# A hybrid layer's expert stage: six heads' queries computed between the experts, and a first gather from one rank

## The chip, the cores and the metric

The kernel runs on the 8 cores of one Trainium2 chip, each of which computes 128 of the 1,024 tokens and shares nothing with the others. The metric is the device time of the slowest core, in microseconds (us). Each core has TensorE (PE in the profile, with its weight loads as PEld), VectorE (DVE), ScalarE (ACT), GpSimd (POOL) and SyncE (SP), and 16 DMA engines that serve its queues. All data is fp32.

## The reference

One layer: attention and a Mamba-2 branch, merged; then PEER, a retrieval of experts; then a gated embedding. Only PEER matters here:

```python
q = (h @ w_q).reshape(b, L, 8, 2, 128)                 # 8 heads, 2 halves
s = jnp.einsum('bshkd,hknd->bshkn', q, sub_keys)       # 128 keys per half
s_top, i_top = lax.top_k(s, 16)
cand = s_top[..., 0, :, None] + s_top[..., 1, None, :] # 16 x 16 sums
sc, pos = lax.top_k(cand, 16)
i1 = take(i_top[..., 0, :], pos // 16); i2 = take(i_top[..., 1, :], pos % 16)
idx, gate = i1 * 128 + i2, softmax(sc)
u, v = u_tab[idx], v_tab[idx]                          # rows of 1,024 each
act = gelu(einsum('thkd,td->thk', u, h)) * gate
out = einsum('thk,thkd->td', act, v)
```

Each token needs 8 x 16 = 128 experts, each with a row of `u` and one of `v`, 8 KB together.

## The kernel before

Two phases (`prefix`, `mix`) end with the residual `x1` at about 502 us of the profile; `peer_phase` is the rest, and each engine's program in it is written out by hand with semaphores.

Line numbers are those of the listing. A **slot** is one expert of each of the 128 tokens; there are 128, sixteen to a head, in order of rank. POOL (L1607 to L1622) issues one indirect DMA per slot: 128 rows of 8 KB, 1.05 MB, into one of the 8 places of `rows` (`RING`). A place is free once the slot eight before has been used by DVE (`dotted`) and by PE (`multiplied`).

Slots are used in **rounds** (L1551): 30 rounds of four slots, then 8 of one. In a round DVE forms the dot of each slot's `u` with `h` (L1841, which waits for the slot's DMA); ACT applies gelu to the round's dots (L1738); DVE multiplies by the gate (`weigh`, L1847); ACT makes a 128 x 128 diagonal per slot (L1743); PE multiplies each diagonal by the slot's `v` into `expert_acc` (L1678), two halves of 512 columns, four records in the trace. On the first round of a head ACT also computes the softmax's exponentials (L1735), and loads the table for them and then that for gelu.

Ahead of the experts PE computes, for all 8 heads in turn, `queries` (L1640, 16 matmuls) and `scores` (L1659, 2 matmuls); ACT copies each out (L1720, L1724). **Routing** a head is three steps on DVE: `best_keys` (top 16 of 128 keys, twice), `best_pairs` (16 x 16 sums and their top 16) and `find_experts` (indices back to table rows, through `find`). Heads 0 and 1 are routed ahead of the first dot; head 0's ranks 0 to 7 are found first, so that POOL can begin (`routed`, L1610). Head `h + 2` is routed in rounds 0, 1 and 2 of head `h` (L1875).

SP loads two 2 MB chunks of the last gate's weights within the phase (L1596): the first once the queries of head 1 are done, the second once those of head 3 are. The weights are split into high and low parts by ACT and DVE in eight pieces (`PIECES`, L1550), one at the end of each of rounds 8 to 15. PE computes `embed` (4 matmuls of 512 columns) before slot 16.

Of the kernel before, what the change touches and what calls it, by code (L numbers as in the profile page):

```python
# [22 lines left out]
ALU = mybir.AluOpType  # L23
AX = mybir.AxisListType
# [1506 lines left out]
def peer_phase(nc, a, const, stream, gate_acc, experts, x1, x_t, x_parts, x2, out_dram, stored):  # L1531
# [3 lines left out]
    with ctx:  # L1535
# [13 lines left out]

        PIECES = {8 + n: divmod(n, 4) for n in range(8)}  # L1550
        ROUNDS = [range(n, n + QUAD) for n in range(0, SLOTS - ALONE, QUAD)] + [range(n, n + 1) for n in range(SLOTS - ALONE, SLOTS)]  # L1551

        rows = sb("rows", [P, RING, 2 * D])
# [4 lines left out]
        best = sb("best", [P, 2, TOP])  # L1558
        index, index_f = sb("index", [P, 2, TOP], U32), sb("index_f", [P, 2, TOP])
        pair, hit = sb("pair", [P, TOP, TOP]), sb("hit", [P, 2, TOP, TOP])  # L1560
        total = sb("total", [P, PEER_HEADS, TOP])
# [44 lines left out]
        @block.gpsimd  # L1606
        def _(pool):  # L1607
            for slot in range(SLOTS):
                r = slot % RING
                if slot == 0:  # L1610

                    pool.wait_ge(routed, 1)
# [12 lines left out]
        def _(pe):  # L1625
# [81 lines left out]
        def _(act):  # L1707
# [7 lines left out]
            act.activation(root[:, 0:1], inverse[:, 0:1], ACT.Sqrt).then_inc(rooted, 1)  # L1715
            for head in range(PEER_HEADS):
                act.wait_ge(queried, head + 1)
                if head >= 2:
                    act.wait_ge(scored, head - 1)
                act.activation(query[:, head % 2, :, :], query_acc[:, head % 2, :, :], ACT.Copy).then_inc(query_kept, 1)  # L1720
                act.wait_ge(scored, head + 1)
                if head == 0:
                    act.wait_ge(root_ready, 1)
                act.activation(score[:, head, :, :], score_acc[:, head % 2, :, :], ACT.Copy,  # L1724
                               scale=root[:, 0:1]).then_inc(score_kept, 1)
            for n, slots in enumerate(ROUNDS):
                first, end = slots[0], slots[-1] + 1
# [42 lines left out]
        def _(dve):  # L1770
# [11 lines left out]

            def search_next(*searches):

                link(*(dve.match_replace(values, best16[:, 0:8], values, LOWEST) for values, best16, _ in searches))
                link(*(dve.max(best16[:, 8:16], values) for values, best16, _ in searches))
# [22 lines left out]
            def find_experts(head):  # L1809
                find(head, TOP // 2 if head == 0 else 0, TOP)  # L1810
                dve.tensor_scalar(neg_top[:, head:head + 1], total[:, head, 0:1], -1.0, None, ALU.mult).then_inc(topped, 1)

            def find(head, at, end):

                ranks, shape = slice(at, end), [P, 2, end - at, TOP]
                link(dve.tensor_scalar(part[:, 0, ranks], place[:, ranks], 4, None, ALU.logical_shift_right),
                     dve.tensor_scalar(part[:, 1, ranks], place[:, ranks], TOP - 1, None, ALU.bitwise_and))
                link(dve.tensor_copy(part_f[:, :, ranks], part[:, :, ranks]))

                link(dve.tensor_tensor(hit[:, :, ranks, :], experts.count[:].unsqueeze(1).unsqueeze(1).to_broadcast(shape),  # L1820
                                       part_f[:, :, ranks].unsqueeze(3).to_broadcast(shape), ALU.is_equal))
# [6 lines left out]
                dve.wait_ge(routed, head + 2 if end == TOP else 1)  # L1828

# [32 lines left out]
            for n, slots in enumerate(ROUNDS):  # L1862
# [6 lines left out]
                if n in PIECES:  # L1869
# [178 lines left out]
```

## Time and profile before

| | |
|---|---|
| Median of 3 runs | 976.5 us (974.82 to 977.5) |
| The profiled execution's own time | 977.95 us |
| Its span, core 0, the slowest | 976.4 us |
| Spans of cores 1 to 7 | 971.8, 957.2, 967.3, 961.3, 952.7, 953.2, 962.0 us |
| Busy on core 0: PE, DVE, ACT, POOL | 82%, 59%, 31%, 21% of the span |
| Experts' matmuls, 512 records | 270.6 us busy, 133.4 us idle before them |
| Dots, 128 | 154.7 us busy, 135.3 us idle before them |
| Gathers, 128 | 12.3 us (median) from issue to landing |
| A chunk of weights | 2048 KB |

The span is from the first to the last instruction of one execution; all times inside it are of that execution. Busy shares are means over the whole span. "DMA share" is the mean busy share of the core's 16 DMA engines in a stretch. A chain of waits is followed back from the last instruction to what released each step. "issue" is time in which an engine waited for nothing that the profile shows.

### The profile page before, as it was taken

The numbers are of one execution on the slowest core, as the hardware profiler recorded it, in microseconds if no ns is written. First come the engines' busy times: TensorE is split into PE (matmuls) and PEld (weight loads), VectorE is DVE, ScalarE is ACT, GpSimd is POOL, SyncE is SP. The second block draws the span as 40 slices with busy tenths as digits, with TensorE's granted clock in tenths as the row PEclk, the third lists the DMA queues.
The fourth block names the chain that finished last, engine by engine and source line by source line (L and its number), as shares of the span: only waits on it lengthen the run. The fifth ranks groups of instructions, "written<-read, shape, count | busy, mean of one in ns | idle before, by whom it ended". The sixth has DMA issues, their size and how long they took to land. (4 is left out here: it accounts for less than half of the span.)

```text
span 976.4 us, 10144 instructions; the slowest of 8 cores (952.7 to 976.4 us)
## 1 busy us (share of the span) xinstructions
PE 796.8 (82%) x3084; PEld 516.4 (53%) x3084; DVE 572.5 (59%) x997; ACT 302.1 (31%) x497; POOL 203.4 (21%) x176
## 2 busy tenths in 40 slices
PE   7998899999999988989987767566767666676676
PEld 5757788888888745656777523222322222232224
DVE  4476756675765635758848454647566656544343
ACT  5244332312313144787611212121222111111123
POOL 6623200000000000000003033334343323333330
PEclk7999999999999999999999879889798879788899
DMA  8502211101100669856998699999999999999990
GB/s 220 149 26 70 90 36 44 44 22 44 32 13 1 191 234 291 304 197 232 322 344 262 260 305 333 317 317 314 332 331 328 319 330 325 324 333 314 310 331 23
DMA packets 29542, 210.17 MB, mean 215 GB/s; under 512 B 4240, under 2 KB 4592, under 8 KB 9648
## 3 DMA queue, kind: packets, MB, share of 16 engines
q0 software_dynamic: 19264, 136.34, 42.9%
q1 hardware_dynamic: 10224, 73.18, 22.7%
q8 instruction: 26, 0.43, 0.2%
q14 instruction: 28, 0.23, 0.1%
HBM read 208.96 MB, written 0.54 MB: 215 GB/s over the span
## 5 line engine op out<-in xcount | busy, mean ns | idle before, releaser
L1678 PE MATMUL peer_expert_acc<-peer_rows,peer_diagonal 128*128 128x512 f32 x512 | 270.6, 688 | 133.4 <-ACT peer_diagonal L1743 128.8
L1620 POOL DMA_INDIRECT peer_rows<-in_peer_uv,peer_expert x128 | 150.2, 1174 | 686.1 <-DVE peer_expert L1826 415.8
L1678 PEld LDWEIGHTS peer_expert_acc<-peer_rows,peer_diagonal 128*128 128x128 f32 x512 | 110.4, 222 | 292.9 <-issue 292.9
L1841 DVE SCALAR_TENSOR_TENSOR peer_rows<-peer_rows,peer_h 128x1024 f32<-128x1024 f32 x128 | 154.7, 1225 | 135.3 <-DMA peer_rows<-in_peer_uv,peer_expert 133.1
L360 PE MATMUL banks<-split_input,prefix_w_hi 128*128 128x512 f32 x320 | 92.8, 413 | 6.6 <-DVE split_input L702 5.3
L360 PE MATMUL prefix_odd_banks<-split_input,prefix_w_hi 128*128 128x512 f32 x320 | 91.5, 408 | 0.0
L1738 ACT ACTIVATE peer_hidden<-peer_hidden 128x4 f32<-128x4 f32 (+1 forms) x38 | 7.8, 205 | 242.9 <-DVE peer_rows L1841 242.8
L751 DVE SCALAR_TENSOR_TENSOR prefix_conv<-prefix_padded,prefix_taps,prefix_conv 128x1024 f32<-128x1024 f32 x60 | 77.1, 1285 | 6.4 <-DVE prefix_padded_c L731 0.4
L360 PEld LDWEIGHTS banks<-split_input,prefix_w_hi 128*128 128x128 f32 x320 | 61.1, 193 | 24.6 <-issue 10.6
L360 PEld LDWEIGHTS prefix_odd_banks<-split_input,prefix_w_hi 128*128 128x128 f32 x320 | 60.5, 190 | 17.1 <-issue 3.3
L360 PE MATMUL banks<-split_input,prefix_w_lo 128*128 128x512 f32 x160 | 51.6, 404 | 0.0
L360 PE MATMUL prefix_odd_banks<-split_input,prefix_w_lo 128*128 128x512 f32 x160 | 50.4, 395 | 0.0
L1743 ACT ACTIVATE peer_diagonal<-const_identity,peer_active 128x128 f32<-128x128 f32 x128 | 41.5, 390 | 15.7 <-DVE peer_active L1847 15.3
L588 ACT ACTIVATE prefix_w_hi<-prefix_w_raw 128x1024 fp32r<-128x1024 f32 x20 | 21.1, 1055 | 70.4 <-PE prefix_odd_banks L360 37.4
L1074 PE MATMUL banks<-stream,halo_h 128*128 128x512 f32 x80 | 36.9, 617 | 3.5 <-ACT mix_v L1228 3.5
L1429 DVE TENSOR_TENSOR split_input<-stream,mix_high 128x2048 fp32r<-128x2048 f32 x16 | 36.2, 2286 | 6.0 <-ACT mix_high L1280 6.0
L695 DVE TENSOR_TENSOR prefix_w_lo<-prefix_w_raw,prefix_w_hi 128x1024 fp32r<-128x1024 f32 x20 | 27.6, 1380 | 14.8 <-ACT prefix_w_hi L588 11.9
L360 PEld LDWEIGHTS banks<-split_input,prefix_w_lo 128*128 128x128 f32 x160 | 30.9, 193 | 7.6
L360 PEld LDWEIGHTS prefix_odd_banks<-split_input,prefix_w_lo 128*128 128x128 f32 x160 | 30.2, 189 | 7.4
L1648 PE MATMUL peer_query_acc<-x_t,stream 128*128 128x128 f32 x256 | 32.4, 288 | 2.0 <-PEq L60 2.0
L1280 ACT ACTIVATE mix_high<-stream 128x2048 fp32r<-128x2048 f32 x16 | 29.8, 1911 | 13.4 <-DMA stream<-in_w_stream 7.3
L1648 PEld LDWEIGHTS peer_query_acc<-x_t,stream 128*128 128x128 f32 x256 | 31.7, 205 | 2.2 <-issue 2.2
(330 smaller groups left out, 1068.8 us busy)
## 6 DMA issues: line engine op xcount, KB each, us to landing
stream<-in_w_stream SPq DMA_DIRECT2D x25, 2048.0 KB, 13.2
prefix_w_raw<-in_w_xbc SPq DMA_DIRECT2D x24, 512.0 KB, 3.4
prefix_staging<-in_x_t SPq DMA_DIRECT2D x8, 512.0 KB, 7.0
peer_rows<-in_peer_uv,peer_expert POOLq DMA_INDIRECT x128, 12.3
prefix_b_nat<-scratch_rel_row POOLq DMA_DIRECT2D x1, 1536.0 KB, 11.0
experts_keys<-in_peer_keys SPq DMA_DIRECT2D x1, 1024.0 KB, 12.7
halo_h<-in_w_ple SPq DMA_DIRECT2D x1, 1024.0 KB, 13.0
experts_gain_row<-in_ffn_gain_row SPq DMA_DIRECT2D x1, 512.0 KB, 13.6
```

The source lines that it names most:

```text
L360: mm = pe.matmul(bank(n)[:, half * HALF:(half + 1) * HALF], w[:, order(n) % 2, k * P:(k + 1) * P], h[:, k, half * HALF:(half + 1) * HALF], ...
L588: act.activation(w_hi[:, order(n) % 2, :], w_raw[:, n % RAW, :], ACT.Copy).then_inc(high, 1)
L695: dve.tensor_tensor(w_lo[:, order(n) % 2, :], w_raw[:, n % RAW, :], w_hi[:, order(n) % 2, :].bitcast(F32), ALU.subtract).then_inc(low, 1)
L751: ins = dve.scalar_tensor_tensor(out=out, in0=source[:, k:k + count], scalar=tap[:, k:k + 1], in1=out, op0=ALU.mult, op1=ALU.add)
L1074: mm = pe.matmul(banks[:, o % 2, :], halo_h[:, k, P:], stream.columns(c, k), start=(k == 0), stop=(k == KD - 1))
L1280: act.activation(high_part(c, half), stream.place(c)[:, HALVES[half], :], ACT.Copy).then_inc(high_made, 1)
L1429: dve.tensor_tensor(stream.rest(c)[:, half, :], stream.place(c)[:, half, :], high_part(c, i).bitcast(F32), ALU.subtract).then_inc(rest_mad ...
L1620: pool.indirect_dma_start(rows[:, r, :], None, a["peer_uv"], bass.IndirectOffsetOnAxis(ap=expert[:, slot:slot + 1], axis=0)).then_inc(gath ...
L1648: mm = pe.matmul(query_acc[:, head % 2, s, :], stream.tile(c, 2 * (head % 2) + s, k), x_t[:, k, :], start=(k == 0), stop=(k == KD - 1))
L1678: mm = pe.matmul(expert_acc[:, half, :], diagonal[:, slot % DIAGONALS, :], rows[:, slot % RING, D + half * HALF:D + (half + 1) * HALF], st ...
L1743: act.activation(diagonal[:, slot % DIAGONALS, :], const.identity, ACT.Copy, scale=active[:, slot:slot + 1]).then_inc(diagonal_made, 1)
L1841: dve.scalar_tensor_tensor(out=u, in0=u, scalar=1.0, in1=h[:], op0=ALU.mult, op1=ALU.mult, accum_out=hidden[:, slot:slot + 1]).then_inc(do ...
```

## The change

On PE only the queries and scores of heads 0 and 1 (`AHEAD`) stand ahead of the experts. Those of heads 2 to 7 are asked in rounds 0, 4, 8, 12, 16 and 20 (`ASKED`): `queries` ahead of the round's slots, `scores` behind them. ACT copies the query behind the round's diagonals and the scores behind the diagonals of the next round. DVE routes the head in the second to fourth round after the asking (`ROUTED`: 2 to 4 for head 2, before 0 to 2). The pieces of the gate's weights move to rounds 22 to 29. The second 2 MB chunk still waits for head 3's queries, which now come in round 4.

Head 0 is routed differently: with only the first 8 keys of each half known, DVE writes the row of rank 0 (key 0 of both) and POOL issues slot 0; then ranks 1 to 7 are found in an 8 x 8 table `near` of sums, slots 1 to 7 follow, and the remaining keys and ranks 8 to 15 are found as before.

```diff
-        PIECES = {8 + n: divmod(n, 4) for n in range(8)}
+        PIECES = {(PEER_HEADS - AHEAD) * TOP // QUAD - 2 + n: divmod(n, 4) for n in range(8)}
+        NEAR = TOP // 2
...
+        ASKED = {(head - AHEAD) * TOP // QUAD: head for head in range(AHEAD, PEER_HEADS)}
+
+        ROUTED = {n + 2 + piece: (piece, head) for n, head in ASKED.items() for piece in range(3)}
...
-                if slot == 0:
-
-                elif slot == TOP // 2 or slot % TOP == 0:
-                    pool.wait_ge(routed, slot // TOP + 2)
+                if slot < 2:
+
+                elif slot == NEAR or slot % TOP == 0:
+                    pool.wait_ge(routed, slot // TOP + 3)
...
-            for head in range(PEER_HEADS):
+            for head in range(AHEAD):
                 queries(head)
                 scores(head)
-            for slot in range(SLOTS):
-                if slot == TOP:
-                    embed()
-
-                pe.wait_ge(diagonal_made, slot + 1)
-                for half in two:
-                    mm = pe.matmul(expert_acc[:, half, :], diagonal[:, slot % DIAGONALS, :],
-                                   rows[:, slot % RING, D + half * HALF:D + (half + 1) * HALF],
-                                   start=(slot == 0), stop=(slot == SLOTS - 1))
-                    if slot == SLOTS - 1:
-                        mm.then_inc(summed, 1)
-                if slot < SLOTS - 1:
-                    mm.then_inc(multiplied, 1)
+            for n, slots in enumerate(ROUNDS):
+                if n in ASKED:
+                    queries(ASKED[n])
+                for slot in slots:
...
+                            mm.then_inc(summed, 1)
+                    if slot < SLOTS - 1:
+                        mm.then_inc(multiplied, 1)
+                if n in ASKED:
+                    scores(ASKED[n])
...
-            for head in range(PEER_HEADS):
+            def keep_query(head):
                 act.wait_ge(queried, head + 1)
                 if head >= 2:
...
+
+            def keep_score(head):
...
+            for head in range(AHEAD):
+                keep_query(head)
+                keep_score(head)
             for n, slots in enumerate(ROUNDS):
...
+                if n in ASKED:
+                    keep_query(ASKED[n])
+                if n - 1 in ASKED:
+                    keep_score(ASKED[n - 1])
...
-                search_next(*searches)
+                if head == 0:
+                    first_experts()
+                drop_first(*searches)
+                find_next(*searches)
+
+            def first_experts():
+
+                where = (flat(near[:]), total[:, 0, :], place[:])
+                link(dve.tensor_copy(index_f[:, :, 0:NEAR], index[:, :, 0:NEAR]),
+                     dve.tensor_tensor(near[:], best[:, 0, 0:NEAR].unsqueeze(2).to_broadcast([P, NEAR, NEAR]),
+                                       best[:, 1, 0:NEAR].unsqueeze(1).to_broadcast([P, NEAR, NEAR]), ALU.add))
+                link(dve.scalar_tensor_tensor(out=expert_f[:, 0:1], in0=index_f[:, 0, 0:1], scalar=float(KEYS),
+                                              in1=index_f[:, 1, 0:1], op0=ALU.mult, op1=ALU.add))
+                dve.tensor_copy(expert[:, 0:1], expert_f[:, 0:1]).then_inc(routed, 1)
+                search_first(where)
+                find(0, 1, NEAR, NEAR, 3)
+                drop_first(where)
 
             def best_pairs(head):
                 link(dve.tensor_copy(index_f[:], index[:]),
                      dve.tensor_tensor(pair[:], best[:, 0, :].unsqueeze(2).to_broadcast([P, TOP, TOP]),
                                        best[:, 1, :].unsqueeze(1).to_broadcast([P, TOP, TOP]), ALU.add))
-                search_first(pairs(head))
                 if head == 0:
-
-                    find(head, 0, TOP // 2)
-                search_next(pairs(head))
+                    link(dve.tensor_copy(pair[:, 0:NEAR, 0:NEAR], near[:]))
+                else:
+                    search_first(pairs(head))
+                    drop_first(pairs(head))
+                find_next(pairs(head))
 
             def pairs(head):
...
             def find_experts(head):
-                find(head, TOP // 2 if head == 0 else 0, TOP)
+                find(head, NEAR if head == 0 else 0, TOP)
...
-            def find(head, at, end):
-
-                ranks, shape = slice(at, end), [P, 2, end - at, TOP]
-                link(dve.tensor_scalar(part[:, 0, ranks], place[:, ranks], 4, None, ALU.logical_shift_right),
-                     dve.tensor_scalar(part[:, 1, ranks], place[:, ranks], TOP - 1, None, ALU.bitwise_and))
+            def find(head, at, end, wide=TOP, bits=4):
...
+                ranks, shape, keys = slice(at, end), [P, 2, end - at, wide], slice(0, wide)
+                link(dve.tensor_scalar(part[:, 0, ranks], place[:, ranks], bits, None, ALU.logical_shift_right),
+                     dve.tensor_scalar(part[:, 1, ranks], place[:, ranks], wide - 1, None, ALU.bitwise_and))
...
-                link(dve.tensor_tensor(hit[:, :, ranks, :], experts.count[:].unsqueeze(1).unsqueeze(1).to_broadcast(shape),
+                link(dve.tensor_tensor(hit[:, :, ranks, keys], experts.count[:, keys].unsqueeze(1).unsqueeze(1).to_broadcast(shape),
                                        part_f[:, :, ranks].unsqueeze(3).to_broadcast(shape), ALU.is_equal))
-                link(dve.tensor_tensor(hit[:, :, ranks, :], hit[:, :, ranks, :], index_f[:].unsqueeze(2).to_broadcast(shape), ALU.mult))
-                link(dve.tensor_reduce(found[:, :, ranks], hit[:, :, ranks, :], AX.X, ALU.add))
...
-                if head + 2 < PEER_HEADS and at // QUAD < len(ROUTE):
-
-                    ROUTE[at // QUAD](head + 2)
+                if n in ROUTED:
+                    piece, later = ROUTED[n]
+                    ROUTE[piece](later)
```

PE, the beginning of the expert stage, before: the rows are queries, scores (`peer_score_acc`), experts' matmuls (`peer_expert_acc`) and `embed` (`banks`).

```order
803 L1648 MATMUL peer_query_acc<-x_t,stream 128x128 x16
804 L1664 MATMUL peer_score_acc<-experts_keys,peer_query 128x128 x2
805 L1648 MATMUL peer_query_acc<-x_t,stream 128x128 x16
806 L1664 MATMUL peer_score_acc<-experts_keys,peer_query 128x128 x2
807 L1648 MATMUL peer_query_acc<-x_t,stream 128x128 x16
808 L1664 MATMUL peer_score_acc<-experts_keys,peer_query 128x128 x2
809 L1678 MATMUL peer_expert_acc<-peer_rows,peer_diagonal 128x512 x32
810 L1655 MATMUL banks<-halo_h,experts_p_t 128x512 x4
811 L1678 MATMUL peer_expert_acc<-peer_rows,peer_diagonal 128x512 x224
```

The same place on PE, of the changed kernel:

```order
795 L1656 MATMUL peer_query_acc<-x_t,stream 128x128 x16
796 L1672 MATMUL peer_score_acc<-experts_keys,peer_query 128x128 x2
797 L1656 MATMUL peer_query_acc<-x_t,stream 128x128 x16
798 L1689 MATMUL peer_expert_acc<-peer_rows,peer_diagonal 128x512 x8
799 L1672 MATMUL peer_score_acc<-experts_keys,peer_query 128x128 x2
800 L1689 MATMUL peer_expert_acc<-peer_rows,peer_diagonal 128x512 x24
801 L1656 MATMUL peer_query_acc<-x_t,stream 128x128 x16
802 L1663 MATMUL banks<-halo_h,experts_p_t 128x512 x4
803 L1689 MATMUL peer_expert_acc<-peer_rows,peer_diagonal 128x512 x8
```

Before, row 809 stands behind eight heads' queries; now row 798 stands behind three heads', and each later head's queries stand behind 32 matmuls of experts.

DVE, head 0 from its first 8 keys on, before:

```order
299 L1781 MAX_INDEX peer_index<-peer_best,peer_score 128x8 x2
300 L1785 MATCH_REPLACE peer_score<-peer_best,peer_score 128x128 x2
301 L1786 MAX peer_best<-peer_score 128x8 x2
302 L1787 MAX_INDEX peer_index<-peer_best,peer_score 128x8 x2
303 L1797 CAST peer_index_f<-peer_index 128x32
304 L1798 TENSOR_TENSOR peer_pair<-peer_best 128x256
305 L1780 MAX peer_total<-peer_pair 128x8
```

The same place on DVE, of the changed kernel (row 303 writes slot 0's rows of the table):

```order
299 L1804 MAX_INDEX peer_index<-peer_best,peer_score 128x8 x2
300 L1826 CAST peer_index_f<-peer_index 128x2x8
301 L1827 TENSOR_TENSOR peer_near<-peer_best 128x64
302 L1829 SCALAR_TENSOR_TENSOR peer_expert_f<-peer_index_f 128x1
303 L1831 CAST peer_expert<-peer_expert_f 128x1
304 L1803 MAX peer_total<-peer_near 128x8
305 L1804 MAX_INDEX peer_place<-peer_total,peer_near 128x8
```

The first write to `expert` moved ahead of the second search of the keys and of the 16 x 16 sums.

## Rows read from the trace of the kernel before

**Rows 1.** The page: DMA busy tenths in 40 slices of 24.4 us.

```profile
DMA  8502211101100669856998699999999999999990
```

**Rows 2.** Cores: span and mean granted TensorE clock.

```profile
core 0: 976.4 us, clock 0.922
core 1: 971.8 us, clock 0.919
```

**Rows 3.** The page: the chain that ended last, by engine.

```profile
DMA 19%; PE 15%; issue 6%; DVE 3%; ACT 3%; POOL 2%; DVEq 0%; ACTq 0%; POOLq 0%
```

**Rows 4.** The chain in order of time: start, us, what; the last gather.

```profile
938.18 14.37 DMA peer_rows<-in_peer_uv,peer_expert
```

**Rows 5.** Windows, core 0: window, us, busy by engine, clock, DMA share, GB/s.

```profile
510.00:520.00 10.00, 8.47 (x74) 8.15 (x73) 7.33 (x34) 1.71 (x4) 0.46 (x1) 1.00 0.64 239
550.00:560.00 10.00, 5.63 (x10) 2.47 (x11) 6.24 (x24) 4.69 (x10) 1.22 (x1) 0.66 0.42 179
560.00:570.00 10.00, 10.00 (x24) 4.09 (x22) 5.92 (x17) 1.48 (x5) 6.82 (x7) 1.00 0.76 242
600.00:700.00 100.00, 65.41 (x125) 26.56 (x125) 59.16 (x146) 21.56 (x51) 36.52 (x30) 0.87 0.99 322
```

**Rows 6.** Windows of 1 us, core 0: where the DMA resumes, and its rate at 550.

```profile
516.00:517.00 1.00, 1.00 (x11) 1.00 (x10) 0.78 (x4) 0.00 (x0) 0.00 (x0) 1.00 1.00 262
550.00:551.00 1.00, 0.00 (x0) 0.00 (x0) 0.00 (x0) 0.98 (x2) 0.00 (x0) 0.97 0.99 418
562.00:563.00 1.00, 1.00 (x3) 0.19 (x2) 0.72 (x4) 0.59 (x3) 0.69 (x2) 1.00 0.70 172
```

**Rows 7.** Timeline, SP: start, us, what; the two chunks of gate weights.

```profile
513.84 0.33 SPq L122 DMA_DIRECT2D stream<-in_w_stream  x1
...
526.56 0.33 SPq L122 DMA_DIRECT2D stream<-in_w_stream  x1
```

**Rows 8.** Timeline, POOL: gathers of slots 0, 7 and 8.

```profile
519.54 1.07 POOL L1620 DMA_INDIRECT peer_rows<-in_peer_uv,peer_expert  x1 [415.75 <-DVE peer_expert L1826]
...
529.44 0.93 POOL L1620 DMA_INDIRECT peer_rows<-in_peer_uv,peer_expert  x1 [0.30 <-issue]
558.78 1.50 POOL L1620 DMA_INDIRECT peer_rows<-in_peer_uv,peer_expert  x1 [28.41 <-DVE peer_rows L1841]
```

**Rows 9.** Timeline, DVE: head 0's routing and the first dots.

```profile
511.84 0.29 DVE L1781 FIND_INDEX8 peer_index<-peer_best,peer_score 128x8 uint32<-128x128 f32 x1
...
514.88 0.43 DVE L1780 MAX8 peer_total<-peer_pair 128x8 f32<-128x256 f32 x1
...
518.50 0.17 DVE L1826 CAST peer_expert<-peer_expert_f 128x8 uint32<-128x8 f32 x1
...
535.59 1.23 DVE L1841 SCALAR_TENSOR_TENSOR peer_rows<-peer_rows,peer_h 128x1024 f32<-128x1024 f32 x1
...
544.39 1.22 DVE L1841 SCALAR_TENSOR_TENSOR peer_rows<-peer_rows,peer_h 128x1024 f32<-128x1024 f32 x1 [2.20 <-DMA peer_rows<-in_peer_uv,peer_expert]
```

**Rows 10.** Timeline, ACT: gelu's table ahead of the first round.

```profile
551.97 1.28 ACT L1738 ACT_TABLE_LOAD   x1
```

**Rows 11.** Timeline, PE: queries, scores, experts and `embed`.

```profile
510.01 3.74 PE L1648 MATMUL peer_query_acc<-x_t,stream 128*128 128x128 f32 x32
...
548.99 0.68 PE L1664 MATMUL peer_score_acc<-experts_keys,peer_query 128*128 128x128 f32 x4 [0.79 <-ACT peer_query L1720]
554.37 15.76 PE L1678 MATMUL peer_expert_acc<-peer_rows,peer_diagonal 128*128 128x512 f32 x32 [4.71 <-ACT peer_diagonal L1743]
...
600.69 3.60 PE L1655 MATMUL banks<-halo_h,experts_p_t 128*128 128x512 f32 x8
...
711.00 8.80 PE L1678 MATMUL peer_expert_acc<-peer_rows,peer_diagonal 128*128 128x512 f32 x16 [4.65 <-ACT peer_diagonal L1743]
```

**Rows 12.** Timeline, PE of core 1: scores of head 3.

```profile
525.87 1.20 PE L1664 MATMUL peer_score_acc<-experts_keys,peer_query 128*128 128x128 f32 x4 [9.29 <-ACT peer_query L1720]
```

**Rows 13.** Windows, core 1, the same columns as core 0's.

```profile
550.00:560.00 10.00, 6.25 (x10) 2.80 (x11) 6.87 (x26) 4.08 (x9) 1.38 (x1) 0.66 0.00 0
```

More of the change, by code:

```diff
@@ L1548, in peer_phase @@
         ALONE = 2 * QUAD
-        PIECES = {8 + n: divmod(n, 4) for n in range(8)}
+        AHEAD = 2
+        PIECES = {(PEER_HEADS - AHEAD) * TOP // QUAD - 2 + n: divmod(n, 4) for n in range(8)}
+        NEAR = TOP // 2
         ROUNDS = [range(n, n + QUAD) for n in range(0, SLOTS - ALONE, QUAD)] + [range(n, n + 1) for n in range(SLOTS - ALONE, SLOTS)]
+        ASKED = {(head - AHEAD) * TOP // QUAD: head for head in range(AHEAD, PEER_HEADS)}
+        ROUTED = {n + 2 + piece: (piece, head) for n, head in ASKED.items() for piece in range(3)}
         rows = sb("rows", [P, RING, 2 * D])
@@ L1559, in peer_phase @@
         index, index_f = sb("index", [P, 2, TOP], U32), sb("index_f", [P, 2, TOP])
+        near = sb("near", [P, NEAR, NEAR])
         pair, hit = sb("pair", [P, TOP, TOP]), sb("hit", [P, 2, TOP, TOP])
@@ L1609, in _ @@
                 r = slot % RING
-                if slot == 0:
-                    pool.wait_ge(routed, 1)
-                elif slot == TOP // 2 or slot % TOP == 0:
-                    pool.wait_ge(routed, slot // TOP + 2)
+                if slot < 2:
+                    pool.wait_ge(routed, slot + 1)
+                elif slot == NEAR or slot % TOP == 0:
+                    pool.wait_ge(routed, slot // TOP + 3)
                 if slot >= RING:
@@ L1668, in _ @@
             pe.wait_ge(experts.arrived, experts.all)
-            for head in range(PEER_HEADS):
+            for head in range(AHEAD):
                 queries(head)
                 scores(head)
-            for slot in range(SLOTS):
-                if slot == TOP:
-                    embed()
-                pe.wait_ge(diagonal_made, slot + 1)
-                for half in two:
-                    mm = pe.matmul(expert_acc[:, half, :], diagonal[:, slot % DIAGONALS, :],
-                                   rows[:, slot % RING, D + half * HALF:D + (half + 1) * HALF],
-                                   start=(slot == 0), stop=(slot == SLOTS - 1))
-                    if slot == SLOTS - 1:
-                        mm.then_inc(summed, 1)
-                if slot < SLOTS - 1:
-                    mm.then_inc(multiplied, 1)
+            for n, slots in enumerate(ROUNDS):
+                if n in ASKED:
+                    queries(ASKED[n])
+                for slot in slots:
+                    if slot == TOP:
+                        embed()
+                    pe.wait_ge(diagonal_made, slot + 1)
+                    for half in two:
+                        mm = pe.matmul(expert_acc[:, half, :], diagonal[:, slot % DIAGONALS, :],
+                                       rows[:, slot % RING, D + half * HALF:D + (half + 1) * HALF],
+                                       start=(slot == 0), stop=(slot == SLOTS - 1))
+                        if slot == SLOTS - 1:
+                            mm.then_inc(summed, 1)
[3 more added lines that the diff above has]
+                    scores(ASKED[n])
             pe.wait_ge(ple_kept, 1)
@@ L1781, in search_first, with drop_first, find_next @@
                 link(*(dve.max_index(index16[:, 0:8], best16[:, 0:8], values) for values, best16, index16 in searches))
-            def search_next(*searches):
+            def drop_first(*searches):
                 link(*(dve.match_replace(values, best16[:, 0:8], values, LOWEST) for values, best16, _ in searches))
+            def find_next(*searches):
                 link(*(dve.max(best16[:, 8:16], values) for values, best16, _ in searches))
@@ L1809, in find_experts @@
             def find_experts(head):
-                find(head, TOP // 2 if head == 0 else 0, TOP)
+                find(head, NEAR if head == 0 else 0, TOP)
                 dve.tensor_scalar(neg_top[:, head:head + 1], total[:, head, 0:1], -1.0, None, ALU.mult).then_inc(topped, 1)
-            def find(head, at, end):
-                ranks, shape = slice(at, end), [P, 2, end - at, TOP]
-                link(dve.tensor_scalar(part[:, 0, ranks], place[:, ranks], 4, None, ALU.logical_shift_right),
-                     dve.tensor_scalar(part[:, 1, ranks], place[:, ranks], TOP - 1, None, ALU.bitwise_and))
+            def find(head, at, end, wide=TOP, bits=4):
+                ranks, shape, keys = slice(at, end), [P, 2, end - at, wide], slice(0, wide)
+                link(dve.tensor_scalar(part[:, 0, ranks], place[:, ranks], bits, None, ALU.logical_shift_right),
+                     dve.tensor_scalar(part[:, 1, ranks], place[:, ranks], wide - 1, None, ALU.bitwise_and))
                 link(dve.tensor_copy(part_f[:, :, ranks], part[:, :, ranks]))
-                link(dve.tensor_tensor(hit[:, :, ranks, :], experts.count[:].unsqueeze(1).unsqueeze(1).to_broadcast(shape),
+                link(dve.tensor_tensor(hit[:, :, ranks, keys], experts.count[:, keys].unsqueeze(1).unsqueeze(1).to_broadcast(shape),
                                        part_f[:, :, ranks].unsqueeze(3).to_broadcast(shape), ALU.is_equal))
-                link(dve.tensor_tensor(hit[:, :, ranks, :], hit[:, :, ranks, :], index_f[:].unsqueeze(2).to_broadcast(shape), ALU.mult))
-                link(dve.tensor_reduce(found[:, :, ranks], hit[:, :, ranks, :], AX.X, ALU.add))
+                link(dve.tensor_tensor(hit[:, :, ranks, keys], hit[:, :, ranks, keys],
+                                       index_f[:, :, keys].unsqueeze(2).to_broadcast(shape), ALU.mult))
+                link(dve.tensor_reduce(found[:, :, ranks], hit[:, :, ranks, keys], AX.X, ALU.add))
                 link(dve.scalar_tensor_tensor(out=expert_f[:, ranks], in0=found[:, 0, ranks], scalar=float(KEYS),
@@ L1826, in find @@
                 dve.tensor_copy(expert[:, head * TOP + at:head * TOP + end], expert_f[:, ranks]).then_inc(routed, 1)
-                dve.wait_ge(routed, head + 2 if end == TOP else 1)
+                dve.wait_ge(routed, head + 3 if end == TOP else 2)
             ROUTE = (best_keys, best_pairs, find_experts)
```

## The prediction

> **What bounds the kernel now.** I read the page's slices first, then the cores, the chain, the windows of the stage, and last the timelines of its beginning. The slices show the DMA nearly full from slice 24 to the last but one, with a weaker stretch ahead of it [rows 1]. Core 0 ends last, 4.6 us behind core 1 [rows 2], and the chain of what ended last is DMA 19% against PE 15% [rows 3]. In a stretch of steady work the DMA engines are busy at a share of 0.99 and move 322 GB/s, while PE is idle a third of the time [rows 5]. So from about 565 us on the core waits for 8 KB rows to arrive: 120 gathers of 1.05 MB at 322 GB/s are 391 us, and from the resumption at 562.3 us [rows 6] to the landing of the last gather at 938.2 + 14.4 = 952.6 us [rows 4] it is 390 us. In such a stage only two things move the end: DMA time left empty, and the rate.
>
> Two holes stand in core 0's DMA. From 510 to 520 us the share is 0.64, that is 3.6 us empty, and from 550 to 570 us it is 0.42 and 0.76, that is 5.8 + 2.4 = 8.2 us empty [rows 5]. Between them, from 516.0 us to 554.2 us (550 plus the busy 4.2 us of that row), all 12.6 MB then asked for are moved: two chunks of 2.1 MB and the 8 gathers that the ring can hold, 329 GB/s on the mean. Then nothing can follow: slot 8 needs slot 0's place, and PE multiplies slot 0 only at 554.37 us [rows 11], since it is busy with eight heads' queries until 549.7 us and ACT's gelu for the first round stands behind the copies of all their scores [rows 10]. The dots of slots 0 to 3 were done by 545.6 us [rows 9].
>
> **The change, part by part.** *Queries between the experts.* PE has 3.7 us of queries and 0.7 us of scores per head [rows 11], so six heads, 27 us, leave the front. What is late next is DVE: it starts the first dot at 535.6 us, not for want of data but because head 1's routing ends there [rows 9]. Four dots of 1.23 us end at 540.5 us if slot 3 has landed by 539.3. It will have: with the second chunk out of the way only 2.1 + 4 x 1.05 = 6.3 MB are ahead of it, at some 290 GB/s 21.7 us from 516.0, or 537.7 us (the 290 is what fits the 12.6 MB with the faster 418 GB/s at the end [rows 6]). From gelu's table load to PE's first matmul it is 554.37 - 551.97 = 2.4 us [rows 10, 11], so PE begins at 542.9 us. From there to slot 8's gather it is 558.78 - 554.37 = 4.4 us, in which PE works at the lower granted clock after idling (0.66 on the mean of that window) [rows 5, 8, 11], and it idled here as well: 547.3 us. From that gather's issue to the DMA's resumption it is 562.3 - 558.8 = 3.5 us [rows 6, 8]: the data flow again at 550.8 us instead of 562.3, 11.5 us earlier.
>
> *The second chunk.* It was moved in the shadow of the stall (issued at 526.56 us [rows 7]); now it is asked for in round 4, near 600 us, when the DMA is full. So 2.1 MB at 322 GB/s, 6.5 us, come back. Net of both: 11.5 - 6.5 = 5.0 us. Counted from the holes it is nearly the same: the queue now empties at 516.0 + 10.5 MB / 329 GB/s = 548 us and stays empty 2.9 us, where 8.2 were empty, which gives 5.3.
>
> *Head 0's first ranks.* The first 8 keys are known at 512.1 us, and slot 0's row needed 6.6 us more, until 518.7 us [rows 9]. Four short instructions (the write of 8 columns takes 0.17 us; with the starts I put 0.25 on each) now write it at 513.1 us, so slot 0 is issued about 6 us earlier, at about 514 us, and slots 1 to 7 some 4 us earlier. Yet a gather needs 3.5 us to flow, which is 517.5 us, and the first chunk, issued at 513.84 us, flows from 516.0 already [rows 6, 7]. So the first hole keeps its size and I take 0 for this part; its ends are a gain of 3.6 us, were the whole hole filled, and a loss of 1 us through a longer chain on DVE. That chain I put at nothing: the search, find and write of 3.9 us (514.88 to 518.7 [rows 9]) go, and the same steps on a quarter to half of the elements come, with one copy and four short instructions more, about 4 us. DVE's chain is the one that sets 542.9, so an error here counts in full, but only once.
>
> *What later rounds carry.* A head's 3.7 us of queries stand ahead of the round in which its predecessor's experts begin, where PE has waited anyway (4.65 us before the round at 711.00 [rows 11]); ACT has two table loads there. That hides them, with 0.9 us to spare; without that cover one round's gathers would be 3.7 us late, still below what is queued: a gather lands 12.3 us after its issue, of which 3.3 are its own transfer and 3.5 the start, so 5.5 us of other gathers lie ahead of it. In round 4 `embed`, 3.6 us [rows 11], stands behind the queries as well, 7.3 us in all; that fits the queue too, and the second chunk arrives then as an additional cover. ACT's copies (two per head), DVE's shifted routing steps and the eight gate pieces, now in rounds 22 to 29, lie in the idle time of engines that are 31% and 59% busy: 0. POOL waits for the same routing events, head 2's two rounds before slot 32 can be issued.
>
> *The neighbour.* Core 1's DMA was empty throughout 550 to 560 us [rows 13], after PE had stood 9.3 us for head 3's scores [rows 12]. In that time core 0 moved 418 GB/s [rows 6] where it moves 322 beside a busy core 1. So the two share a source. Core 1 gains more than core 0 (its whole empty time of 13 to 14 us less 2, so some 11 us), and core 0 then ends some 4.6 + 11 - 5 = 10 us behind it instead of 4.6. The additional 5.7 us run at 418 instead of 322 GB/s, which saves 5.7 x (1 - 322/418) = 1.3 us; 0 to 2.5 is its range.
>
> The Trainium skill's page HBM Reference, section "Specifications (TRN2)", says that the two cores of a pair share one memory domain, about 358 GB/s each when both stream, about 425 alone. The trace agrees on the 425 (418) and is lower beside a neighbour (322). By that page's figures the second chunk would cost 5.9 us and the neighbour's early end save 0.9 us, a total of 11.5 - 5.9 + 0.9 = 6.5 us; no term above uses them.
>
> **The sum** of the profiled execution: 977.95 - 5.0 - 1.3 = 971.65 us. That execution was 1.45 us above the median of 976.5, so against the median it is 970.2; I say **970 us**. The end of the program, from the last landing on, is the same code.
>
> **The rivals.** *More than the sum, 964 us.* The first hole closes too, and waits such as core 1's 9.3 us, part of whose kin sits in core 0's start, don't return: 8.2 + 3.6 = 11.8 us, 964.7. For it: slot 0 is ready before the chunk flows. Against it: the start of a gather takes 3.5 us, and the chunk's 2.1 MB must still be moved in full time. *No change, 974 to 979 us.* The first round is not bound by DVE but by its data or by a late engine: if slot 3 lands at 544 us as before [rows 9], PE begins 4 us later and the net of 5.0 us falls to about 1: 975. For it: gathers now compete with the first chunk earlier, and at 290 GB/s my margin is 1.6 us. Against it: 2.1 MB less are in the queue. *Slower, 984 us.* PE stalls inside the loop: core 1's wait of 9.3 us lay just behind head 3's queries [rows 12], when gathers had filled the DMA. If such a wait comes with every asked head in the loop (five), a round's PE work is late by 9.3 + 3.7 - 4.65 = 8.4 us, of which 5.5 are covered by the queue; five times 2.9 us are 14.5 us, 984.5 us. It decides from a delay of 5.5 us in a round. Against it: PE stands idle ahead of each round, time in which what it lacks can come.
>
> **How the numbers follow.** Forecast (966 to 973) 0.56; more than the sum 0.16; no change 0.19; slower 0.09. About 0.3%, 2.9 us, is what a measurement of this kernel tells from no change, so faster is below 973.6 us, slower above 979.4. The forecast's cases and the second lie below, and a fifth of the no-change case too, less a little of the forecast's upper edge: faster 0.76, same 0.15, slower 0.09. The range 962 to 978 leaves out about 2 in 10: the far end of the deep case and the slower one.
>
> **What would show it.** In the changed profile PE's first expert matmul should start near 543 us on core 0 and slot 8's gather near 547; slot 0's near 514. The DMA share of 550 to 560 us should be above 0.9, that of 510 to 520 still near 0.65. The second chunk should be issued near 600 us. The rate afterwards should stay near 322 GB/s at 0.99, and the last gather should land near 946. PE's idle time before rounds 8, 12, 16 and 20 should fall to about 1 us, with no gather later than before. I am wrong if the first dot starts later than 538, if a new hole of over 2 us stands between 560 and 900 us, or if core 0's rate falls once core 1's hole is gone.

## The result

| | before | after |
|---|---|---|
| Median of 10 runs each | 976.8 us | 969.5 us |
| Ratio, after to before | | 0.9887 (95%: 0.9843 to 0.9931) |
| Ratio in the session of `ahead4`, the same kernel | | 0.9895 (0.9867 to 0.9922) |
| Mean span of the 8 cores, the same session | 957.0 us | 950.5 us |

Some executions of either kernel are disturbed, with one die at a lower clock; all ratios and mean spans of this document leave them out, the medians don't, which is why 969.5 over 976.8 is not the ratio. The kernel is faster by 1.1%, some 11 us; 0.7% was forecast.

The cores of the changed kernel, span and clock:

```profile
core 0: 960.2 us, clock 0.920
core 1: 953.1 us, clock 0.929
...
core 7: 961.2 us, clock 0.921
```

Against [rows 2]: core 0 is 16 us shorter and core 1 19, and another core now ends last. In the page's slices the weaker stretch is nearly gone:

```profile
DMA  8512211011000369964998899999999999999990
```

and in the page's shares of the chain by engine, to be read beside [rows 3], DMA comes first:

```profile
DMA 22%; PE 14%; issue 4%; DVE 3%; ACT 2%; POOL 2%; DVEq 0%; POOLq 0%; ACTq 0%
```

The following rows are of core 0, the core of the rows of before. Windows: the columns are those of [rows 5].

```profile
510.00:520.00 10.00, 7.43 (x65) 7.08 (x63) 7.49 (x41) 1.08 (x3) 4.05 (x5) 1.00 0.56 200
540.00:550.00 10.00, 7.85 (x12) 3.47 (x13) 5.25 (x11) 3.40 (x10) 1.58 (x2) 0.61 0.77 285
550.00:560.00 10.00, 9.33 (x25) 4.06 (x23) 2.47 (x4) 1.55 (x4) 5.43 (x6) 1.00 0.98 302
600.00:700.00 100.00, 71.23 (x193) 34.53 (x191) 52.22 (x132) 17.88 (x47) 35.61 (x32) 0.88 0.99 334
```

The hole of 8.2 us from 550 us on is a hole of 2.3 us ahead of 550; the one at 510 us stands, at 4.4 us (a share of 0.56) where it was 3.6. The rate beside a busy neighbour is 334 GB/s, where [rows 5] had 322. The timelines of POOL, DVE, ACT, PE and SP, in this order:

```profile
513.35 1.07 POOL L1628 DMA_INDIRECT peer_rows<-in_peer_uv,peer_expert  x1 [409.35 <-DVE peer_expert L1831]
...
546.68 0.94 POOL L1628 DMA_INDIRECT peer_rows<-in_peer_uv,peer_expert  x1 [21.86 <-DVE peer_rows L1883]
...
534.99 1.23 DVE L1883 SCALAR_TENSOR_TENSOR peer_rows<-peer_rows,peer_h 128x1024 f32<-128x1024 f32 x1
...
539.75 1.28 ACT L1757 ACT_TABLE_LOAD   x1 [15.16 <-DVE peer_rows L1883]
...
542.15 9.87 PE L1689 MATMUL peer_expert_acc<-peer_rows,peer_diagonal 128*128 128x512 f32 x16 [23.98 <-ACT peer_diagonal L1762]
...
593.52 0.33 SPq L122 DMA_DIRECT2D stream<-in_w_stream  x1
```

PE waits for the diagonals now, these for gelu, and gelu for the dots, which follow one another from 535 us without a gap: DVE sets this start, as the prediction had it. Slot 8's gather comes at 546.7 us, where [rows 8] had 558.8.

Two distances serve for all that follows, read from the timelines of each core: **Q** is the start of the first query matmul, **Q to 8** goes from it to slot 8's gather, and **8 to 127** from there to the last slot's gather. Within one profile the cores enter the stage 9 to 20 us apart; the distances take that out. They are of one profiled execution each, and "8 to 127" of the same kernel differs by several us from core to core and from session to session, so compare it within a session. All in us; the last column has the mean span over the runs that the ratio is of. The sessions, each with its own runs of before: the first two rows; `only_queries` to `after_no_chunk`; `ahead4`, `early_dots`, `hold_gathers` and the changed kernel once more; the last three rows.

| kernel | Q to 8, cores 0 to 3 | Q to 8, cores 4 to 7 | 8 to 127, mean | ratio to before | mean span less that of before |
|---|---|---|---|---|---|
| before | 55.1, 62.1, 53.9, 61.8 | 51.1 to 51.3 | 371.3 | | |
| changed, first profile | 43.8, 43.8, 42.2, 43.7 | 43.5 to 43.8 | 374.9 | 0.9887 | |
| changed, in the session of `ahead4` | 43.6 to 43.8 | 43.7 to 44.8 | 373.1 | 0.9895 | -6.5 |
| `only_queries` | 43.6 to 44.8 | 43.6 to 43.8 | 370.4 | 0.9894 | -7.3 |
| `only_near` | 55.9, 57.3, 57.1, 57.6 | 51.1 to 52.6 | 366.3 | 1.0024 | +1.8 |
| `before_no_chunk` | 53.7, 59.9, 53.7, 61.5 | 51.0 to 51.3 | 365.2 | 0.9995 | -0.6 |
| `after_no_chunk` | 43.9, 43.8, 43.8, 42.2 | 43.8 | 365.2 | 0.9881 | -11.0 |
| `ahead4` | 47.3, 43.8, 44.4, 47.5 | 44.6 to 48.3 | 363.3 | 0.9868 | -10.4 |
| `early_dots` | 30.5 to 31.9 | 29.2 to 31.7 | 379.4 | 0.9861 | -9.9 |
| `hold_gathers` | 53.6, 54.4, 53.7, 57.4 | 51.3 to 52.4 | 366.7 | one run | |
| `halves` | 44.3 to 44.4 | 44.1 to 44.9 | 372.3 | 0.9908 | -8.2 |
| `ahead4_halves` | 44.3 to 45.3 | 44.5 to 45.3 | 365.2 | 0.9841 | -11.6 |
| `all_three` | 34.3 to 36.2 | 31.9 to 34.9 | 375.5 | 0.9848 | -13.1 |

The ratios' intervals reach 0.2 to 0.5% to either side, 0.6 to 0.7% for the last two.

### The profile page after: what moved, and what is told of

Its sections match the earlier page's. It is cut to its first block and busy times, and to the rows that moved or that the text cites. A ratio compares the mean times of both kernels' runs of the same rounds, so it can differ in the third digit from the quotient of the medians.

```text
span 961.2 us, 10153 instructions; the slowest of 8 cores (950.9 to 961.2 us)
## 1 busy us (share of the span) xinstructions
PE 791.8 (82%) x3084; PEld 515.4 (54%) x3084; DVE 571.6 (59%) x1002; ACT 301.1 (31%) x497; POOL 198.5 (21%) x176
## 5 line engine op out<-in xcount | busy, mean ns | idle before, releaser
L1628 POOL DMA_INDIRECT peer_rows<-in_peer_uv,peer_expert x128 | 146.5, 1144 | 672.3 <-DVE peer_expert L1831 409.5
L1429 DVE TENSOR_TENSOR split_input<-stream,mix_high 128x2048 fp32r<-128x2048 f32 x16 | 36.2, 2288 | 3.6 <-ACT mix_high L1280 3.6
## 6 DMA issues: line engine op xcount, KB each, us to landing
peer_rows<-in_peer_uv,peer_expert POOLq DMA_INDIRECT x128, 11.3
halo_h<-in_w_ple SPq DMA_DIRECT2D x1, 1024.0 KB, 10.9
experts_gain_row<-in_ffn_gain_row SPq DMA_DIRECT2D x1, 512.0 KB, 13.1
```

The source lines that it names most:

```text
L1429: dve.tensor_tensor(stream.rest(c)[:, half, :], stream.place(c)[:, half, :], high_part(c, i).bitcast(F32), ALU.subtract).then_inc(rest_mad ...
L1628: pool.indirect_dma_start(rows[:, r, :], None, a["peer_uv"], bass.IndirectOffsetOnAxis(ap=expert[:, slot:slot + 1], axis=0)).then_inc(gath ...
```

## Experiments

### Each half of the change alone

`only_queries` keeps the order of the queries and routes head 0 as before:

```diff
-                if head == 0:
-                    first_experts()
...
-                if head == 0:
-                    link(dve.tensor_copy(pair[:, 0:NEAR, 0:NEAR], near[:]))
-                else:
-                    search_first(pairs(head))
-                    drop_first(pairs(head))
+                search_first(pairs(head))
+                if head == 0:
+                    find(head, 0, NEAR)
+                drop_first(pairs(head))
```

> The queries of heads 2 to 7 between the experts, head 0 routed as before. Theory (the end is set by the DMA time left empty, and the second hole is what closed): first gather back at 6 us after that of the changed kernel, PE's first expert matmul at the same time (within 1 us, since DVE's routing of head 1 sets it), and a time within 2 us of the changed kernel's, 964 to 972 us. Rival (the earlier first gather brings a part of the gain): 3 to 6 us longer than the changed kernel.

Measured: 0.9894 (0.9861 to 0.9927), as much as the whole change gains. The first gather comes 16 us behind Q as before, and slot 8's at Q + 43.6 to 44.8 us as in the changed kernel.

`only_near` keeps the other half:

```diff
-        AHEAD = 2
+        AHEAD = PEER_HEADS
...
+        PIECES = {8 + n: divmod(n, 4) for n in range(8)}
+        ROUTED = {(head - 2) * TOP // QUAD + piece: (piece, head) for head in range(2, PEER_HEADS) for piece in range(3)}
```

> Head 0's rank 0 gathered first and ranks 1 to 7 from the 8 by 8 table, all queries ahead of the experts as before. Theory: the first gather is issued 6 us earlier, but PE's first expert matmul stays behind eight heads' queries near 554 us, the DMA queue only runs empty earlier, and the time is that of before within 2 us (975 to 978). Rival: the earlier data count, 4 to 6 us shorter, 971.

Measured: 1.0024 (0.9989 to 1.0058), no difference that can be told. The second hole is where it was; windows of its core 0:

```profile
540.00:550.00 10.00, 8.51 (x72) 8.19 (x72) 1.35 (x4) 1.62 (x5) 0.00 (x0) 1.00 0.97 387
550.00:560.00 10.00, 4.87 (x10) 2.40 (x11) 4.80 (x22) 5.09 (x11) 0.00 (x0) 0.66 0.24 99
560.00:570.00 10.00, 10.00 (x24) 4.29 (x23) 7.36 (x19) 1.48 (x5) 7.15 (x6) 1.00 0.67 208
```

10.9 us are empty from 550 to 570 us, against 8.2 in [rows 5]: what is fetched earlier only leaves the queue empty earlier. So no gain from the rank that is gathered first is seen in either setting, though one of 1 to 3 us could hide in these intervals. One thing did change: PE's long wait on cores 1 and 3, which comes back below, was 4.2 and 4.3 us instead of 9.3 and 8.4, and the mean spans of these two cores fell by 3.3 and 5.8 us. Those of cores 0 and 2 rose by 1.2 and 2.3, and those of cores 4 to 7 by 5.1 on the mean, at a granted clock of 0.917 against 0.926, so the slowest core was as slow as before.

### The second chunk

Both kernels without its load (the second half of the gate's weights is then not the right one):

```diff
-            for c in (GATE_CHUNK, GATE_CHUNK + 1):
+            for c in (GATE_CHUNK,):
...
-                    stream.wait(act, GATE_CHUNK + half)
+                    stream.wait(act, GATE_CHUNK if half == 0 else GATE_CHUNK + 1 - stream.PLACES)
```

> The kernel before without the load of the second 2 MB chunk of gate weights. Theory: the chunk lies in the shadow of the stall there, so without it the hole is 6 us longer and the time the same, 975 to 978 us. Rival (all bytes count alike): 6.5 us shorter, 970.

> The changed kernel without the load of the second 2 MB chunk of gate weights. Theory: in the changed kernel the chunk is moved when the DMA is full, so without it the time is 6.5 us shorter than the changed kernel's, 957 to 963 us. Rival (the chunk is hidden in the small gaps of the DMA): within 2 us of the changed kernel's.

Measured: before without it 0.9995 (0.9974 to 1.0016), so there it cost nothing. The changed kernel without it 0.9881 (0.9841 to 0.9920) against 0.9894 for `only_queries` in the same session, a difference within the noise: the expected 6.5 us in the time weren't seen. The distances are finer. 8 to 127 is 365.2 us without the chunk in either kernel. In the same session it is 366.3 with the chunk asked for early (`only_near`) and 370.4 with it inside the stage (`only_queries`), so by the distances the chunk costs 1.1 us when it is asked for early and 5.2 when inside. (The changed kernel's 374.9 is of another session, in which the kernel before, with the chunk asked for early, has 371.3 where `only_near` has 366.3 here; so it is no measure of the chunk.) The mean span is 3.7 us shorter than that of `only_queries`. I take the price as some 4 to 5 us per core, a little less than forecast; the time of the slowest core doesn't resolve it.

### Four heads ahead

`ahead4` asks for the chunk early again; the rounds of `ROUTED` and `PIECES` stay as in the changed kernel:

```diff
-        AHEAD = 2
+        AHEAD = 4
...
+        ASKED = {(head - 2) * TOP // QUAD: head for head in range(AHEAD, PEER_HEADS)}
...
```

> The changed kernel with the queries of four heads ahead of the experts instead of two (heads 4 to 7 asked in rounds 8, 12, 16 and 20), so that the second 2 MB chunk is asked for near 526 us again. Theory (only empty DMA time and bytes count): slot 3 lands later since the chunk is ahead of it, slot 8's gather comes about 5 us later than in the changed kernel, but the queue lasts 6 us longer too: same time within 3 us. Rival (the front of queries counts): PE starts the experts where DVE lets it, no difference in slot 8's gather, and the chunk's 6.5 us are won: 6 us shorter. If the late cores 0 to 3 of the kernel before come from what PE does behind head 3's queries, they are 2 to 10 us later than cores 4 to 7 in slot 8's gather again.

`after_again` is the changed kernel once more, in the same session:

> The changed kernel as it is, beside the kernel before and the variants of this call. Both theories: 1.0 to 1.3% below the kernel before, slot 8's gather 43.8 us after the first query matmul on every core. If the part with rank 0 is worth nothing (theory), its spans are those of the kernel with the queries between the experts alone, within 2 us; if it costs something, they are 2 to 5 us longer.

Measured: 0.9868 (0.9835 to 0.9901) against 0.9895 (0.9867 to 0.9922) for the changed kernel beside it, and 3.9 us less of mean span. The intervals overlap, so the gain over the changed kernel rests on the mean span. Both theories missed a part: slot 8's gather came 0 to 4.5 us later, not 5, and the mean span was shorter. Core 0's windows show why:

```profile
530.00:540.00 10.00, 0.00 (x0) 0.00 (x0) 6.21 (x12) 0.00 (x0) 0.00 (x0) 0.50 0.96 319
540.00:550.00 10.00, 7.28 (x10) 3.12 (x11) 4.36 (x11) 2.77 (x6) 0.94 (x1) 0.56 0.98 324
550.00:560.00 10.00, 8.78 (x21) 3.72 (x20) 3.86 (x7) 1.48 (x5) 5.62 (x5) 1.00 0.97 341
```

The share never falls: the chunk fills what is the second hole in the changed kernel. Heads 2 and 3 ahead of the experts cost nothing that is seen, because PE stood idle for 24 us there. For the same reason PE's wait ahead of head 3's scores, which is back on cores 0 to 3 with 3.8 to 4.3 us, no longer makes these cores the late ones at slot 8. As for `after_again`, its ratio and distances are as expected, and its mean span, 6.5 us below before against 7.3 for `only_queries`, is within the 2 us.

### Earlier dots

`early_dots` begins the experts some 13 us earlier:

```diff
-            for step in ROUTE:
-                step(1)
...
+                if n < len(ROUTE):
+                    ROUTE[n](1)
```

and has rounds of one slot for slots 0 to 3.

> The changed kernel with rounds of one slot for slots 0 to 3, and head 1's three routing steps behind the rounds of slots 0, 1 and 2 instead of ahead of the first dot. Theory: slot 8's gather comes 10 us or more earlier (Q + 32 instead of Q + 43.8 us, Q being the first query matmul), the second hole of some 2 to 3 us in the DMA is gone, and the time is 2 to 3 us shorter than the changed kernel's. Rival: DVE now waits for ACT in each single round, the routing of head 1 comes late and slot 16's gather waits: no gain or a loss of 3 us.

Measured: 0.9861 (0.9827 to 0.9895). The mean span is 3.4 us below the changed kernel's. Q to 8 fell by 13 us and 8 to 127 rose by 6, and the second hole is gone on every core. Of the 13 us the mean span kept 3.4, about what had stood empty there (2.3 us on core 0 of the changed kernel); the distances of the two single profiles would say 7.

### The wait behind the queries

In the table cores 0 to 3 of the kernel before are 3 to 11 us late at slot 8, and cores 4 to 7 are not. PE begins head 3's scores late: 9.29 us on core 1 [rows 12], and on core 3 of the same profile

```profile
527.55 1.19 PE L1664 MATMUL peer_score_acc<-experts_keys,peer_query 128*128 128x128 f32 x4 [8.37 <-ACT peer_query L1720]
```

But PE waits there for ACT's copy of the query, and the copy was late too. On core 1 ACT and SP both start at 525.2 us:

```profile
525.23 0.38 ACT L1720 ACTIVATE peer_query<-peer_query_acc 128x256 f32<-128x256 f32 x1 [11.65 <-remote]
...
525.16 0.33 SPq L122 DMA_DIRECT2D stream<-in_w_stream  x1
```

SP waits for one thing only, the signal that PE gives at the end of head 3's queries. The trace has that signal at 525.1 us, and the end of these matmuls, which is modelled, at 516.6. So it is head 3's queries on PE, or their signal, that are late, and not the scores.

`hold_gathers` asks whether this comes from the gathers:

```diff
                     pool.wait_ge(routed, 1)
+                    pool.wait_ge(queried, 5)
```

> The kernel before, with POOL's first gather held back until head 4's queries are done. Theory A (PE stands behind head 3's queries on cores 0 to 3 because gathers fill the DMA queues by then, and something it needs comes over them): the waits of 3.5 to 9.3 us ahead of head 3's scores are gone, and all cores have the same distance from the first query matmul to head 7's scores. Theory B (it does not depend on the gathers): the waits stand where they stood, 8 to 9 us on cores 1 and 3.

Measured: the waits moved. On core 1 head 3's scores (the first row) now follow after 0.79 us, and head 5's (the last), some 6 us behind the first gather (520.75 us), are the late ones:

```profile
515.62 0.68 PE L1665 MATMUL peer_score_acc<-experts_keys,peer_query 128*128 128x128 f32 x4 [0.79 <-ACT peer_query L1721]
520.67 0.68 PE L1665 MATMUL peer_score_acc<-experts_keys,peer_query 128*128 128x128 f32 x4 [0.79 <-ACT peer_query L1721]
527.38 0.68 PE L1665 MATMUL peer_score_acc<-experts_keys,peer_query 128*128 128x128 f32 x4 [2.45 <-issue]
```

So of Theory A it holds that the wait follows the first gathers; the wait is shorter (1.5 to 4.1 us), on cores 0 and 2 it comes at two heads, and that all cores would be alike fell. What holds PE's queries up no row names ("issue", "remote"), and that stays open; that something comes over the full DMA queues is argued, not shown.

### The first hole

The first chunk in two halves:

```diff
...
+                if c == GATE_CHUNK:
+                    for part in two:
+                        sp.wait_ge(queried, part + 1)
+                        cols = slice(part * KD * HALF // 2, (part + 1) * KD * HALF // 2)
+                        sp.dma_start(flat(stream.place(c))[:, cols], a["w_stream"][c * P:(c + 1) * P, cols]).then_inc(
+                            stream.arrived[c % stream.PLACES], 16)
+                    continue
...
```

on the changed kernel (`halves`), on `ahead4`, and on `ahead4` with `early_dots` (`all_three`).

> The changed kernel with the first 2 MB chunk of gate weights loaded in two halves, the first once head 0's queries are done (its half of the place is free then), the second once head 1's are. Theory: the first hole (510 to 516 us in the profile before, 3 to 4 us) is closed by the 1 MB that flows 4 us earlier, and the time is 2 to 3.5 us shorter than the changed kernel's (ratio to the kernel before 0.986 instead of 0.9895). Rival (the first hole is followed by a second one anyway, since the queue then runs empty earlier): no gain, the second hole grows by 3 us.

> Four heads' queries ahead of the experts, and the first chunk in two halves. Theory: with four ahead there is no second hole, so the closed first hole counts in full: 3 us shorter than with four ahead alone, ratio 0.983 to 0.985 to the kernel before, mean core about 943 to 944 us. Rival: the queue runs empty 3 us earlier and the second hole appears: the same as with four ahead alone.

> Four heads' queries ahead, rounds of one slot for slots 0 to 3 with head 1's routing behind them, and the first chunk in two halves. Theory (only empty DMA time counts): no hole is left between the first chunk and the last gather, so it is at most 1 us better than four ahead with halves. Rival (the front of PE's work counts in itself): as slot 8's gather comes 10 us earlier it is several us shorter.

Measured: 0.9908 (0.9874 to 0.9942), 0.9841 (0.9770 to 0.9912), 0.9848 (0.9786 to 0.9909). For `halves` the rival was right: the mean span is 8.2 us below before, the changed kernel's 6.5 and 7.3 in other sessions. Core 0's windows:

```profile
512.00:516.00 4.00, 3.37 (x26) 3.19 (x25) 0.49 (x3) 0.86 (x2) 0.00 (x0) 0.81 0.88 311
516.00:520.00 4.00, 3.26 (x25) 3.08 (x24) 2.95 (x18) 0.38 (x1) 1.07 (x1) 0.81 0.47 180
...
548.00:552.00 4.00, 4.00 (x6) 1.64 (x5) 3.41 (x7) 0.51 (x3) 0.17 (x1) 0.50 0.26 109
552.00:556.00 4.00, 4.00 (x9) 1.60 (x9) 0.12 (x1) 1.20 (x3) 1.71 (x2) 0.92 0.36 80
```

The first hole moved behind the halves (2.1 us at 516), and the second grew from 2.3 to 5.5 us. With four heads ahead 3 us were expected; the mean span is 11.6 us below before against 10.4, across two sessions, which shows no gain. `all_three` has almost no empty time left between the first chunk and the last gather and is 1.5 us better in the mean span, near the 1 us of its theory and not the several us of the rival. The three kernels with four heads ahead can't be told from one another by the time, but all beat the kernel before, by 1.3 to 1.6%; `ahead4` is the simplest.

## Why the prediction was right, and where it was short

*The first start.* Forecast for core 0: DVE's dots at 535.6, PE at 542.9, slot 8's gather at 547.3, 11.5 us earlier. Measured: 535.0, 542.2, 546.7; from Q, 55.1 to 43.8, 11.3 us. These steps held. (The 3.5 us from a gather's issue to its data was that one core's: on cores 1, 2, 3, 6 and 7 of the same profile, whose queues were empty as well, it was 2.1 to 2.4.)

*The second chunk.* Asked for at 593.5 us, forecast near 600. For its 6.5 us the runs show 3.7 in the mean span and 5.2 in the distance, so the term was probably a little too large.

*Head 0's first ranks.* Taken at 0, from -1 to 3.6: alone and within the change no gain is seen, and 1 to 3 us could hide in the intervals. The share of 510 to 520 us, forecast near 0.65, fell to 0.56. Slot 0 at 513.35 us (forecast 514), dots at the same distance from Q (32.1 us, before 31.9).

*Later rounds.* PE waits 2.3, 2.1 and 1.5 us ahead of rounds 8, 12 and 16 and not at all ahead of 20 (forecast about 1), and there was no new hole. Inside the loop PE's signal at the end of a head's queries was late on no core, so the slower rival had nothing to stand on:

```profile
645.24 3.73 PE L1656 MATMUL peer_query_acc<-x_t,stream 128*128 128x128 f32 x32
651.26 7.10 PE L1689 MATMUL peer_expert_acc<-peer_rows,peer_diagonal 128*128 128x512 f32 x16 [2.29 <-ACT peer_diagonal L1762]
...
695.79 3.73 PE L1656 MATMUL peer_query_acc<-x_t,stream 128*128 128x128 f32 x32
701.58 7.10 PE L1689 MATMUL peer_expert_acc<-peer_rows,peer_diagonal 128*128 128x512 f32 x16 [2.06 <-ACT peer_diagonal L1762]
```

*The sum.* 6.3 us were forecast for a core; the mean core won 6.5 (changed) and 7.3 (`only_queries`). The time, which is that of the slowest core, won some 11. The step that was short is the one on the neighbour: I saw core 1's empty 13 us and its wait of PE, and used them only for the bandwidth that they leave to core 0. But the wait makes cores 1 and 3 the late ones in most runs. Of 33 runs of the kernel before, over the three sessions of experiments, the slowest core was one of 0 to 3 in 32, mostly 1 or 3; in those of the changed kernel and of `only_queries` it was any. The change took 18 us from Q to 8 on cores 1 and 3 (62.1 to 43.8 and 61.8 to 43.7) and 7.5 on cores 4 to 7, since PE has nothing urgent at the place where it stood. The spans say the same: from before to `only_queries` the mean span of cores 0 to 3 fell by 10.7 us (961.6 to 950.9), that of cores 4 to 7 by 3.8 (953.8 to 950.0). In that session the time stood 11.1 us above the mean span before and 7.4 for `only_queries`: 3.6 us more, which with 7.3 is the 10.9 us of the time. No run took the wait away and left the rest, so this last part is read from where the spans fell.

The rival "more than the sum" had named this: 0.9887 of 976.5 is 965.5 us, nearer to its 964 than to 970. Of its two reasons the waits did not return; the first hole did not close.

*The neighbour's 1.3 us.* In the changed kernel core 1's last gather landed 7.1 us ahead of core 0's (929.3 and 936.3), in the kernel before 4.7; 10 was forecast. In that time core 0 did move 418 GB/s. The last gather of core 1, that of core 0, and a window of core 0:

```profile
916.63 12.63 DMA peer_rows<-in_peer_uv,peer_expert
...
921.24 15.09 DMA peer_rows<-in_peer_uv,peer_expert
...
928.00:932.00 4.00, 2.51 (x6) 1.03 (x7) 2.10 (x5) 1.00 (x3) 0.00 (x0) 1.00 0.99 418
```

By the forecast's own working the 2.4 us more are worth 0.6 us, not 1.3. No run isolates the term.

*The rate.* That core 0 runs at 322 GB/s from 600 to 700 us was that one execution: the same core has 334 in the changed kernel and 333 to 339 in the other profiles. The rate forecast to stay near 322 is the miss here, and most of why the last gather landed at 936.3 us and not near 946. It is also part of why the two profiled executions differ by 15 us and the runs by 11. Why one pair of cores was slower in one execution I can't say.

## What to carry to other kernels

Where a stage lives on a full DMA queue, count its empty time and its bytes, and fill the emptiness with bytes that must be moved anyway: work taken off another engine's front pays only as far as the queue stood empty, and an earlier first transfer only moves the hole. Read these distances on every core, from an event of the core's own: the time is that of the worst core, and a wait that stands on two cores of eight can be worth half as much again as the mean gain.

## What the runs showed of the hardware

- PE's queries on cores 0 to 3 are held up, so that the scores wait 1.5 to 9.3 us, within about 14 us of the core's first indirect gathers and at one head or two; cores 4 to 7 showed it in no profile. It moves with the gathers.
- Cores 0 and 1, which exchange no data, share a source all the same: where core 1's DMA is empty, core 0 moves 418 GB/s [rows 6, 13], and 322 to 339 beside a busy one.
- Cores enter the stage at different times, 490 to 514 us over all profiles and 9 to 20 us apart within one; that is as much as the gain or more, and no experiment here touched it.
